# Hyena long convolutions split by even and odd steps, with half-step phases in the tables; imaginary products summed on GpSimd

## The chip, the cores and the metric

The kernel runs on one core of a Trainium2 chip. The metric is the device time of one execution in microseconds (us), as the median of several runs. One execution is also profiled; its trace is where every duration below comes from.

## The reference, cut to what matters

One encoder layer over two sequences, a prompt of 1024 steps and a sample of 512, width 1024, all in float32. Two branches (dilated window attention, and hyena) are gated, merged, projected and normalised. The change touches the hyena branch alone:

```python
u_c = short_conv(u_hy)                 # 3 taps per channel
hv, hx1, hx2 = split(u_c)
filt = _hyena_filters(s, ...)          # (length, 2 orders, forward/backward, 1024)
zz = hx1 * _long_conv(hv, filt[:, 0, 0], filt[:, 0, 1], skip[0])
zz = hx2 * _long_conv(zz, filt[:, 1, 0], filt[:, 1, 1], skip[1])

def _long_conv(z, h_fwd, h_bwd, skip):
    kcirc = concat([h_fwd, 0, h_bwd[:0:-1]])                 # 2 * length
    y = irfft(rfft(z, 2 * length) * rfft(kcirc))[:length]
    return y + z * skip
```

The Fourier transforms are matrix products with tables of cosines and sines. A transform of 1024 points (sequence of 512 steps) is split by radix 8 into four groups of 128 frequencies, called pairs 0 to 3 below, each with a real and an imaginary half.

## The kernel before, in words

The program has three stages that follow one another, each written out by hand for five engines with semaphores. In the first (0 to about 565 us) TensorE projects the hyena inputs (`u_tile`) and, between those tiles, generates the filter taps (`early_pair`, VectorE's `early_filter`); GpSimd adds and subtracts forward and backward taps (`early_sums`) and stores them (tensor `s_sums`, and for the long sequence also all raw taps, `s_taps`). In the second (to about 1335 us) TensorE alternates attention and projections; in spare slots, VectorE and ScalarE turn the stored taps into "pieces" (`piece_first`, `piece_second`, `piece_hi`, `piece_low`), butterflied and split in two float16 halves, and store them in `s_ks`, two slabs for each item. The third does the convolutions (to about 1884 us). After it come the gates, the merge and the output projection.

The convolutions are 12 items, in the order of `ITEMS`. Items 0 to 7 are long ones: 256 channels of the 1024-step sequence, for one of the two orders. Items 8 to 11 are wide ones: 512 channels of the 512-step sequence. A long convolution of 1024 steps is two halves of 512 steps; before the change the halves are the earlier and the later half of the sequence, and three kernel spectra are needed (one for equal halves, two for unlike ones, which come as sum and difference).

For item i the engines do this:

- TensorE: `K`, the second slab's kernel spectra (`filter_dft`, float16 tables, three products for each term); `Z`, the signal's spectra (`signal_dft`, float32), pair by pair into PSUM banks 4 to 7, so that pair 2 reuses the banks of pair 0; `T`, the next item's signal turned to time-major (`to_time`); `I`, the inverse transforms, `I0` to `I3`, one for each pair (`inverse`); `N`, the next item's first slab (`filter_dft` of units 0 to 4).
- VectorE: `product(i)`, pair by pair, real half and imaginary half, from PSUM times the kernel spectrum into the buffers `pq`; then `time_butterfly(i+1)`; then `recombine(i, 0)` and `recombine(i, 1)`, which need all four inverse blocks of their half and write the item's output. Only then `product(i+1)` is started.
- GpSimd: `combine_long(i, p)` for each pair: the sum of the two real products, then from real and imaginary sums the spectrum `yf`, a subtraction and an addition. Its end raises `f_y`, for which `I` of that pair waits.
- ScalarE copies spectra, transposes and inverse blocks out of PSUM.

Each matrix product on float32 operands shows as two records in the trace, each transpose and each float16 product as one.

Of the kernel before, what the change touches and what calls it, by code (L numbers as in the profile page):

```python
# [120 lines left out]
def dft(L):  # L121
# [23 lines left out]
    def ang(c, ks):  # L145
        return 2 * np.pi * (np.outer(n2[c * P:(c + 1) * P], ks) % n) / n

    def iang(ks):
        return 2 * np.pi * (np.outer(ks, n2) % n) / n
# [47 lines left out]
TAB = dft(SS)  # L197
SLAB = SS // 4
LENS = (SP, SS)
KERNEL_TABS = [n for n in range(TAB["fwd"].shape[1] // P)  # L200
               if n in {tab for p in TAB["pairs"] for part in ((0, 2, 3) if p is TAB["pairs"][0] else (0, 1)) for _, _, tab in p[part]}]
# [5 lines left out]
def constants():  # L207
# [3 lines left out]
         "dec0": decay_table(SP), "dec1": decay_table(SS)}  # L211
    c["fwd"], c["inv"] = TAB["fwd"], TAB["inv"]
    c["ident"] = np.eye(P, dtype=np.float32)
    kernel_tab = TAB["fwd"].reshape(P, -1, P)[:, KERNEL_TABS]
# [34 lines left out]
def build(nc, ins, cst, y_p, y_s):  # L249
    dram = {}  # L250
    for name, shape in (("uc", [3 * KD, P, UC_W]), ("og", [3, T, 2, OW]), ("hy", [KD, P, T]),
                        ("hn", [P, KD * HC]), ("taps", [8, P, 8 * 2 * FQ]), ("sums", [16, P, 4 * 2 * FQ]),
                            ("ks", [12, 2, P, 8 * 2 * FQ]), ("brow", [P, HEADS, 3 * BANK]), ("brow1", [HEADS, 3 * BANK])):
        dram[name] = nc.dram_tensor("s_" + name, shape, F32, kind="Internal")
    uc_d, og_d, hy_d, hn_d, brow_d, brow1_d, taps_d, sums_d, ks_d = (
        dram[n].ap() for n in ("uc", "og", "hy", "hn", "brow", "brow1", "taps", "sums", "ks"))
    w_in, w_a, w_h, w_o = ins["w_in"][0], ins["w_branch_a"][0], ins["w_branch_h"][0], ins["w_out"][0]

    with ExitStack() as ctx:
# [57 lines left out]
        f_scale, f_descale, f_negative = (wsc[:, SC + 12 + i:SC + 13 + i] for i in range(3))  # L317
# [67 lines left out]
        odd = part(2 * FQ)  # L385
        iv_early.append(part(BANK))
        iv_u, iv_v, iv_a, iv_b = (hs[:, n, :] for n in range(4))
        yo = hs_words[:, 8 * FQ:12 * FQ]
        iv_long = iv_early + [pq[0][:, BANK * n:BANK * n + BANK] for n in range(4)]
        iv_wide = [pq[x][:, 4 * FQ + BANK * n:4 * FQ + BANK * n + BANK] for x in range(2) for n in range(2)]  # L390
        iv_wide += [kf_words[:, 20 * FQ + BANK * n:20 * FQ + BANK * n + BANK] for n in range(2)] + [hs[:, 6 + n, :] for n in range(2)]
# [24 lines left out]
        def hg16(a, n):  # L416
# [32 lines left out]
        ld_dec, taps_out, sums_out, ld_piece, px_out = (  # L449
            [sem(f"{n}{i}") for i in range(2)] for n in ("ld_dec", "taps_out", "sums_out", "ld_piece", "px_out"))  # L450
# [101 lines left out]
        def filter_units(i):  # L552

            return 9 if wide(i) else 14
# [18 lines left out]
        for i in range(NI):  # L573
# [7 lines left out]
            if i + 1 < NI:  # L581
                tt.append(take(NTILE // 2))
# [2044 lines left out]
```

## Time and profile before

| | before |
|---|---|
| median of 3 runs (lowest, highest) | 2691.35 us (2690.87, 2692.02) |
| the profiled execution's own time, and its span | 2692.71 us, 2690.9 us |
| busy: TensorE, VectorE, ScalarE, GpSimd | 2571.4, 1665.7, 951.5, 454.8 us |
| share of the chain that ended last: TensorE, VectorE, DMA | 84%, 6%, 4% |
| mean granted TensorE clock | 0.983 |

The busy times say how much each engine does in the whole span, not where it is waited for. Records of the engines in one stretch, in order of time, say that; they stand in the section of rows. In a row of windows the columns are: the stretch, its length, then busy time and (count of instructions) of TensorE, of its weight loads, of VectorE, ScalarE and GpSimd, then the granted TensorE clock as a share of its full speed, the busy share of the DMA engines, and GB/s. In a trace PE is TensorE, DVE VectorE, ACT ScalarE, POOL GpSimd.

### The profile page before, as it was taken

The page shows a single profiled execution, that of the slowest core. Times are in us where ns is not written, and L with a number is a line of the kernel's source. Part 1 is how long each engine was busy: PE and PEld are TensorE (multiplying, and loading weights), DVE is VectorE, ACT ScalarE, POOL GpSimd, SP SyncE. Part 2 cuts the span into 40 slices and gives each one's busy share as a digit, 9 for nine tenths or more (in the row PEclk, how much of TensorE's full clock was granted, in tenths as well). Part 3 has the DMA queues.
Part 4 walks back from the last instruction along what each step waited for, and adds up shares of the span by engine and source line. Part 5 has one row for each costly group of instructions (what it writes and reads, how often), then busy time and mean ns, then how long its engine had stood idle before and what let it go on. Part 6 is the DMA issues. An engine that isn't in the chain of part 4 may idle for free.

```text
span 2690.9 us, 35720 instructions
## 1 busy us (share of the span) xinstructions
PE 2571.4 (96%) x14020; PEld 1499.6 (56%) x14020; DVE 1665.7 (62%) x2353; ACT 951.5 (35%) x1803; POOL 454.8 (17%) x446
## 2 busy tenths in 40 slices
PE   6999999999999999999799999899979999999997
PEld 3444443466667767666556666566434444444486
DVE  5656656456767677666479898866883334533543
ACT  5322221245555555555433333232441112311232
POOL 0103235300000000000045353513100000000000
PEclk9999999999999999999799999999999999999999
DMA  5735663433433444434622433526422120110132
GB/s 192 283 104 192 239 237 143 172 112 130 163 133 136 147 153 146 159 124 171 241 89 104 149 144 110 185 110 217 141 84 79 63 78 17 47 32 32 55 95 79
DMA packets 153455, 355.73 MB, mean 132 GB/s; under 512 B 8137, under 2 KB 110773, under 8 KB 146504
## 3 DMA queue, kind: packets, MB, share of 16 engines
q1 hardware_dynamic: 134504, 245.03, 26.8%
q0 software_dynamic: 18640, 102.11, 9.8%
q10 hardware_dynamic: 144, 6.29, 0.7%
q8 instruction: 113, 1.85, 0.3%
q14 instruction: 54, 0.44, 0.1%
HBM read 221.19 MB, written 138.51 MB: 134 GB/s over the span
## 4 chain that ended last, share of the span: by engine, by line
PE 84%; DVE 6%; DMA 4%; issue 2%; ACT 2%; SPq 0%; POOL 0%; DVEq 0%; ACTq 0%; POOLq 0%
PE ps L1283 57%; PE ps L1471 6%; PE ps L1526 6%; PE ps L1464 5%; PE ps L1440 3%; PE ps L1412 2%; PE ps L1425 2%; PE ps L1363 2%; DMA s_og<-mem 2%; DMA mem<-c_dec 1%; PE ps L1544 1%; DVE mem L2447 1%; DMA s_hy<-mem 1%; ACT mem L839 1%; DVE mem L864 1%
## 5 line engine op out<-in xcount | busy, mean ns | idle before, releaser
L1283 PE MATMUL ps<-mem 128*128 128x512 f16 (+1 forms) x9312 | 1747.3, 348 | 19.1 <-DVE mem L864 5.4
L1283 PEld LDWEIGHTS ps<-mem 128*128 128x128 f16 x9312 | 927.8, 102 | 808.8 <-issue 73.0
L839 ACT ACTIVATE mem<-mem 128x2048 f16<-128x2048 f32 (+1 forms) x56 | 108.6, 1940 | 388.7 <-DVE mem L857 388.5
L2148 DVE TENSOR_TENSOR mem<-ps,mem 128x512 f32<-128x512 f32 (+2 forms) x144 | 79.7, 554 | 199.0 <-PE ps L1412 198.4
L1471 PE MATMUL ps<-mem 128*128 128x512 f16 (+1 forms) x1080 | 193.8, 338 | 0.0
L864 DVE SCALAR_TENSOR_TENSOR mem<-mem 128x2048 f16<-128x2048 f32 (+1 forms) x56 | 129.5, 2312 | 78.7 <-ACT mem L839 78.7
L1756 ACT ACTIVATE mem<-ps 128x512 f32<-128x512 f32 (+1 forms) x144 | 72.2, 501 | 283.9 <-PE ps L1425 283.5
L827 POOL PARTITION_ALL_REDUCE mem<-mem x56 | 45.3, 811 | 749.7 <-DVE mem L820 728.6
L1464 PE MATMUL ps<-mem 128*128 128x512 f32 x384 | 169.6, 592 | 1.1 <-DVE mem L2279 1.1
L1526 PE MATMUL ps<-mem 128*128 128x256 f32 x768 | 169.1, 379 | 0.0
L1526 PEld LDWEIGHTS ps<-mem 128*128 128x128 f32 x768 | 144.5, 190 | 19.5 <-issue 0.5
L1471 PEld LDWEIGHTS ps<-mem 128*128 128x128 f16 x1080 | 106.2, 98 | 86.7 <-issue 9.1
L1748 ACT ACTIVATE mem<-mem 128x256 f32<-128x256 f32 (+1 forms) x288 | 129.6, 455 | 43.2 <-DVE mem L2154 42.9
L2204 DVE TENSOR_TENSOR mem<-mem 128x1024 f16<-128x1024 f32 x96 | 117.0, 1219 | 35.2 <-ACT mem L1775 34.6
L1183 POOL DMA_DIRECT2D s_og<-mem x72 | 39.4, 548 | 588.1 <-ACT mem L1764 574.0
L2256 DVE TENSOR_TENSOR mem<-ps,mem 128x1024 f32<-128x1024 f32 x112 | 129.3, 1211 | 9.4 <-PE ps L1464 9.3
L2082 DVE SCALAR_TENSOR_TENSOR mem<-ps,mem 128x512 f32<-128x512 f32 x96 | 67.8, 742 | 104.8 <-PE ps L1363 76.1
L1925 ACT ACTIVATE mem<-ps,mem 128x512 f32<-128x512 f32 x69 | 46.1, 683 | 238.6 <-PE ps L1283 238.6
L820 DVE TENSOR_REDUCE mem<-mem 128x1 f32<-128x2048 f32 (+1 forms) x56 | 123.2, 2202 | 7.2 <-DMA mem<-in_w_in 7.0
L1464 PEld LDWEIGHTS ps<-mem 128*128 128x128 f32 x384 | 72.9, 190 | 83.9 <-issue 79.9
L1440 PE MATMUL ps<-mem 128*128 128x64 f32 x896 | 119.0, 271 | 0.0
L1440 PEld LDWEIGHTS ps<-mem 128*128 128x128 f32 x896 | 114.8, 197 | 0.0
(195 smaller groups left out, 2583.2 us busy)
## 6 DMA issues: line engine op xcount, KB each, us to landing
s_ks<-mem SPq DMA_DIRECT2D x96, 512.0 KB, 2.6
mem<-s_ks SPq DMA_DIRECT2D x23, 2048.0 KB, 8.7
mem<-in_w_in SPq DMA_DIRECT2D x44, 1024.0 KB, 5.5
s_uc<-mem POOLq DMA_DIRECT2D x24, 768.5 KB, 6.0
mem<-s_uc SPq DMA_DIRECT2D x18, 1024.0 KB, 5.9
s_sums<-mem POOLq DMA_DIRECT2D x16, 1024.0 KB, 4.4
s_taps<-mem POOLq DMA_DIRECT2D x8, 2048.0 KB, 8.4
mem<-s_sums SPq DMA_DIRECT2D x32, 512.0 KB, 4.0
```

Source lines behind the costliest of these rows:

```text
L820: dve.tensor_reduce(amax[b % 3], raw_of(b).rearrange("p k c -> p (k c)"), AX.X, ALU.max, apply_absolute_value=True).then_inc(S["w_amax"], 1)
L839: act.activation(w_place(b)[:, 0, 0:chunks(b)], raw_of(b), ACT.Copy, scale=wscale[b % 3]).then_inc(S["w_hi"], 1)
L864: dve.scalar_tensor_tensor(w[:, 1], raw_of(b), wscale[b % 3], w[:, 0], ALU.mult, ALU.subtract).then_inc(S["w_lo"], 1)
L1283: mm = pe.matmul(out, lhs(a, k), rhs(b, k), start=(k == 0 and x == 0), stop=(k == kc - 1 and x == 2))
L1440: mm = pe.matmul(ps[:, 6 + t % 2, c], pt[N % 2][:, x, P * b:P * b + P], vring[:, 2 * v_slot(H, vi // 2) + vi % 2, c], start=(b == 0), stop ...
L1464: mm = pe.matmul(out, ftab[:, P * tab:P * tab + P], a[:, comp, :], start=(x == 0), stop=(x == len(terms) - 1))
L1471: mm = pe.matmul(out, ftab16[:, a, KERNEL_TABS.index(tab), :], slab[:, xs, z, b, j, :], start=(y == 0 and v == 0), stop=(y == len(terms) - ...
L1526: mm = pe.matmul(ps[:, fbank(u), FQ * lane + oc:FQ * lane + oc + w], yf[:, 2 * p + b, FQ * im + c:FQ * im + c + P], itab[:, col:col + w], ...
L1748: act.activation(pr[N % 2][:, x, 0:kw], lg[N % 2][:, x, 0:kw], ACT.Exp, bias=o[:, c:c + 1], accum_out=o[:, c + HH:c + HH + 1]).then_inc(S[ ...
L2148: dve.tensor_tensor(l[:, :, c0:c1], ps[:, 2 + N % 2, :].rearrange("p (x c) -> p x c", x=2)[:, :, c0:c1], bias, ALU.add).then_inc(S["a_bias ...
L2204: dve.tensor_tensor(piece_part(p, z, 1), px_half(p, z if shifted(p) else 1 - z), piece_part(p, z, 0), ALU.subtract).then_inc(S["p_lo"], 1)
L2256: op = dve.tensor_tensor(o.rearrange("p k a c -> p (k a) c"), z.unsqueeze(1).to_broadcast([P, 4, FQ]), k.rearrange("p k a c -> p (k a) c") ...
```

## The change

The long sequence is no longer cut in an earlier and a later half, but in its even and its odd steps. Even and odd outputs then need only two kernel spectra, the one of the even taps and the one of the odd taps; a half step of phase that the odd lane needs is put into its own set of tables (`dft(SS, 1)`), for the signal, the kernel and the inverse. What follows from it in the code:

- `K` of a long item has 4 units of 12 products with 256 columns in place of 9 units of 6 products with 512. `Z` does the same columns as 256 and 256, since the lanes have tables of their own.
- The order of TensorE's and ScalarE's work is written by `order(i)`: `T` comes ahead of `Z2` where the next item is of order 1, and between `I0` and `I1` where not; `K` is two groups.
- In `combine_long` GpSimd also adds the two imaginary products; VectorE did that at the end of `product_long`.
- `recombine` works in place, with more waits between its steps, and writes its output in two operations of 512 elements in place of one of 1024.
- GpSimd forms sums of even and of odd taps, two sets for each long unit in place of one, after the fourth pair of tap tiles in place of the second. Raw taps are not stored any more. All pieces take the short way; the longer one of slab 1 (`shifted`) is gone.
- Tables are larger: float16 tables 28 in place of 15 (1.84 MB, were 0.98), signal tables 26 in place of 17 (1.70 MB, were 1.11), inverse tables 1.70 MB (were 0.85).

```diff
+        def order(i):
+            more = i + 1 < NI
+            stored = more and ITEMS[i + 1][2] == 1
+            turn_next = [("T", i + 1)]
+            out = [] if wide(i) else [("K", (5, 7)), ("Z", 0), ("K", (6, 8)), ("Z", 1)]
+            out += [("Z", p) for p in range(4)] if wide(i) else (turn_next if stored else []) + [("Z", 2), ("Z", 3)]
+            out += (turn_next if stored and wide(i) else []) + [("I", 0)] + (turn_next if more and not stored else []) + [("I", 1)]
+            out += [("N", range(K0_UNITS))] if more and not wide(i) else []
+            out += [("I", 2), ("I", 3)]
...
             def early_sums(u):
-                h, sums = taps_of(u), early_sum[u % 2]
-                pool.wait_ge(S["f_gen_used"], 2 * first_pair(u) + 4)
...
+                pool.wait_ge(S["f_gen_used"], 2 * first_pair(u) + (8 if long else 4))
+                for n in range(SUM0[u], SUM0[u + 1]):
+                    h, sums = taps_of(u), early_sum[n % 2]
+                    if long:
+                        h = h[:, n - SUM0[u]:8:2, :]
...
             def combine_long(i, p):
...
                 nc.gpsimd.tensor_tensor(yf[:, 2 * p:2 * p + 2, :].rearrange("p b c -> p (b c)"), pr[:, 0:4 * FQ], pr[:, 4 * FQ:8 * FQ],
                                         ALU.add).then_inc(S["f_r"], 1)
+                wait_free(pool, uz[i][2 * p + 1])
+                nc.gpsimd.tensor_tensor(pi[:, 0:4 * FQ], pi[:, 0:4 * FQ], pi[:, 4 * FQ:8 * FQ], ALU.add).then_inc(S["f_im"], 1)
...
-                    else:
-                        m = n - K0_UNITS
-                        mm = kernel_spectrum(full, pairs[m][0] if m < 4 else pairs[0][3] if m == 4 else pairs[m - 5][2], second, both)
+                    else:
+                        for x in range(2):
+                            p, im = 2 * ((n - K0_UNITS) % 2) + x, (n - K0_UNITS) // 2
+                            mm = kernel_spectrum(full[:, FQ * x:FQ * x + FQ], 1, p, im, second, im)
...
             def product_long(i, p):
...
-                settle()
-                wait_free(dve, um)
-                pi = pq[2 + p % 2]
-                dve.tensor_tensor(pi[:, 0:4 * FQ], pi[:, 0:4 * FQ], pi[:, 4 * FQ:8 * FQ], ALU.add).then_inc(S["f_im"], 1)
```

What stands on GpSimd for two pairs of a long item, before (the names in brackets are the semaphores waited for: `bank_free` 4 and 6 say that VectorE has done the real products of the pair):

```order
L1191 TENSOR_TENSOR mem<-mem 128x1024 [waits bank_free4]
L1195 TENSOR_TENSOR mem<-mem 128x2x256 [waits f_im,f_r]
L1196 TENSOR_TENSOR mem<-mem 128x2x256
L1191 TENSOR_TENSOR mem<-mem 128x1024 [waits bank_free6]
L1195 TENSOR_TENSOR mem<-mem 128x2x256 [waits f_im,f_r]
L1196 TENSOR_TENSOR mem<-mem 128x2x256
```

And now:

```order
L1198 TENSOR_TENSOR mem<-mem 128x1024 [waits bank_free4]
L1201 TENSOR_TENSOR mem<-mem 128x1024 [waits bank_free5]
L1204 TENSOR_TENSOR mem<-mem 128x2x256 [waits f_im,f_r]
L1205 TENSOR_TENSOR mem<-mem 128x2x256
L1198 TENSOR_TENSOR mem<-mem 128x1024 [waits bank_free6]
L1201 TENSOR_TENSOR mem<-mem 128x1024 [waits bank_free7]
L1204 TENSOR_TENSOR mem<-mem 128x2x256 [waits f_im,f_r]
L1205 TENSOR_TENSOR mem<-mem 128x2x256
```

A second operation of 1024 elements has come between the real sum and the two that make `yf`.

On VectorE, from the last product of a long item to the first steps of its `recombine`, before:

```order
L2266 TENSOR_TENSOR mem<-mem 128x1024 [waits bank_free7,dve_steps]
L2055 TENSOR_TENSOR mem<-mem 128x1024 [waits bank_free3,bank_ready7,bank_free2,dve_steps,bank_free1,bank_free0]
L2056 TENSOR_TENSOR mem<-mem 128x1024
L2059 SCALAR_TENSOR_TENSOR mem<-mem 128x512 [waits dve_steps]
L2060 SCALAR_TENSOR_TENSOR mem<-mem 128x512
L2061 SCALAR_TENSOR_TENSOR mem<-mem 128x512
L2062 SCALAR_TENSOR_TENSOR mem<-mem 128x512
L2329 TENSOR_TENSOR mem<-mem 128x512 [waits bank_free2,bank_free3,f_post,dve_steps]
L2330 TENSOR_TENSOR mem<-mem 128x512
```

And now:

```order
L2256 TENSOR_TENSOR mem<-ps,mem 128x1024 [waits f_y,bank_ready7]
L2256 TENSOR_TENSOR mem<-ps,mem 128x1024
L2077 TENSOR_TENSOR mem<-mem 128x1024 [waits bank_free1,bank_ready7,bank_free0,dve_steps,bank_free3,bank_free2]
L2078 TENSOR_TENSOR mem<-mem 128x1024
L2081 SCALAR_TENSOR_TENSOR mem<-mem 128x512 [waits dve_steps]
L2082 SCALAR_TENSOR_TENSOR mem<-mem 128x512
L2083 SCALAR_TENSOR_TENSOR mem<-mem 128x512
L2084 SCALAR_TENSOR_TENSOR mem<-mem 128x512
L2327 TENSOR_TENSOR mem<-mem 128x512 [waits bank_free0,bank_free1,f_post,dve_steps]
L2329 TENSOR_TENSOR mem<-mem 128x512 [waits dve_steps]
```

The imaginary sum ahead of the butterfly is gone, and the four opening steps of `recombine` wait for one another. The order of product, butterfly and recombine is as it was.

## Rows read from the trace of the kernel before

**Rows 1.** Windows: busy time by engine, one long item, then clock columns.
```profile
1456.05:1502.90 46.85, 46.85 (x222) 30.41 (x220) 42.34 (x51) 16.83 (x30) 22.06 (x14) 1.00 0.37 129
```

**Rows 2.** Timeline of TensorE: start, length, engine, line, shape, count.
```profile
1462.92 1.91 PE L1544 MATMUL ps<-mem 128*128 128x128 f32 x16
1464.66 7.07 PE L1526 MATMUL ps<-mem 128*128 128x256 f32 x32
1471.57 6.06 PE L1471 MATMUL ps<-mem 128*128 128x256 f16 x54
1477.47 7.07 PE L1526 MATMUL ps<-mem 128*128 128x256 f32 x32
1484.38 4.05 PE L1471 MATMUL ps<-mem 128*128 128x512 f16 x18
1488.26 3.60 PE L1464 MATMUL ps<-mem 128*128 128x512 f32 x8
```

**Rows 3.** Timeline of VectorE, the same item; idle time before in brackets.
```profile
1472.92 1.21 DVE L2055 TENSOR_TENSOR mem<-mem 128x1024 f32<-128x1024 f32 x1
1474.06 2.29 DVE L2056 TENSOR_TENSOR mem<-mem 128x1024 f32<-128x1024 f32 x1
...
1483.58 0.69 DVE L2329 TENSOR_TENSOR mem<-mem 128x512 f32<-128x512 f32 x1 [3.76 <-ACT mem L1846]
1484.19 0.68 DVE L2330 TENSOR_TENSOR mem<-mem 128x512 f32<-128x512 f32 x1
...
1485.39 0.68 DVE L2334 TENSOR_TENSOR mem<-mem 128x512 f32<-128x512 f32 x1
1486.11 0.42 DVE L2336 TENSOR_TENSOR mem<-mem 128x256 f32<-128x256 f32 x1
...
1495.62 2.35 DVE L2256 TENSOR_TENSOR mem<-ps,mem 128x1024 f32<-128x1024 f32 x2
```

**Rows 4.** Timeline of GpSimd, the same item and the next one's start.
```profile
1473.14 2.12 POOL L1195 TENSOR_TENSOR mem<-mem 128x512 f32<-128x512 f32 x1 [1.23 <-DVE mem L2266]
1475.22 2.25 POOL L1196 TENSOR_TENSOR mem<-mem 128x512 f32<-128x512 f32 x1
...
1498.05 2.35 POOL L1191 TENSOR_TENSOR mem<-mem 128x1024 f32<-128x1024 f32 x1 [1.15 <-DVE mem L2256]
1501.83 1.27 POOL L1195 TENSOR_TENSOR mem<-mem 128x512 f32<-128x512 f32 x1 [1.43 <-DVE mem L2266]
```

**Rows 5.** Groups by line, VectorE's imaginary sum: count, busy, mean ns, idle.
```profile
L2266 DVE TENSOR_TENSOR mem<-mem 128x1024 f32<-128x1024 f32 x32 | 43.6, 1363 | 3.3
```

**Rows 6.** Timeline of VectorE: first product of items 0, 1, 7 and 8.
```profile
1349.73 2.35 DVE L2256 TENSOR_TENSOR mem<-ps,mem 128x1024 f32<-128x1024 f32 x2 [6.75 <-PE ps L1464]
...
1401.92 2.35 DVE L2256 TENSOR_TENSOR mem<-ps,mem 128x1024 f32<-128x1024 f32 x2
...
1683.01 2.35 DVE L2256 TENSOR_TENSOR mem<-ps,mem 128x1024 f32<-128x1024 f32 x2
...
1731.02 0.68 DVE L2279 TENSOR_TENSOR mem<-ps,mem 128x512 f32<-128x512 f32 x1
```

**Rows 7.** Timeline of TensorE: what followed two idle stretches (item 8; gates).
```profile
1745.60 3.35 PE L1544 MATMUL ps<-mem 128*128 128x128 f32 x16 [5.38 <-DMA mem<-s_uc]
1748.79 13.98 PE L1526 MATMUL ps<-mem 128*128 128x256 f32 x64
...
2018.06 4.45 PE L1283 MATMUL ps<-mem 128*128 128x512 f16 x12 [4.19 <-DVE mem L2401]
```

**Rows 8.** Windows (columns of rows 1): behind the first of those idle stretches.
```profile
1745.60:1747.00 1.40, 1.40 (x7) 1.40 (x8) 0.00 (x0) 0.19 (x1) 0.00 (x0) 0.50 0.98 421
```

**Rows 9.** Chain that ended last, end of the attention stage: start, length.
```profile
1258.61 6.85 DMA s_og<-mem
```

**Rows 10.** Timeline of VectorE, a wait for a filter load in the first stage.
```profile
458.14 0.75 DVE L2082 SCALAR_TENSOR_TENSOR mem<-ps,mem 128x512 f32<-128x512 f32 x1 [14.12 <-DMA mem<-c_dec]
```

**Rows 11.** Windows (columns of rows 1): most of the attention stage.
```profile
600.00:1000.00 400.00, 397.71 (x2763) 276.38 (x2762) 271.82 (x379) 206.14 (x483) 28.72 (x46) 1.00 0.41 142
```

More of the change, by code:

```diff
@@ L194, in dft, with used_tables, table_columns @@
             "inv": np.concatenate(inv, axis=1).astype(np.float32), "pairs": pairs, "units": units}
-TAB = dft(SS)
-SLAB = SS // 4
+TABS = (dft(SS, 0), dft(SS, 1))
 LENS = (SP, SS)
-KERNEL_TABS = [n for n in range(TAB["fwd"].shape[1] // P)
-               if n in {tab for p in TAB["pairs"] for part in ((0, 2, 3) if p is TAB["pairs"][0] else (0, 1)) for _, _, tab in p[part]}]
+def used_tables(half, first, others):
+    pairs = TABS[half]["pairs"]
+    return sorted({(half, tab) for n, p in enumerate(pairs) for part in (others if n else first) for _, _, tab in p[part]})
+SIGNAL_TABS = used_tables(0, (0, 1), (0, 1)) + used_tables(1, (0, 1), (0, 1))
+KERNEL_TABS = used_tables(0, (0, 2, 3), (0, 1)) + used_tables(1, (0, 1), (0, 1))
+INVW = TABS[0]["inv"].shape[1]
+def table_columns(tables):
+    fwd = [t["fwd"].reshape(P, -1, P) for t in TABS]
+    return np.stack([fwd[half][:, tab] for half, tab in tables], axis=1)
 TOK0 = (0, SP)
@@ L564, in take @@
             return [place(next(turns) % 4) for _ in range(n)]
[L566 to L570 removed]
+        def order(i):
[7 more added lines that the diff above has]
+            out += [("I", 2), ("I", 3)]
+            out += [("N", range(0 if wide(i) else K0_UNITS, FILTER_UNITS))] if more and wide(i + 1) else []
+            return out
         tt, uk, uz, ui = [take(NTILE // 2)], [dict(enumerate(take(K0_UNITS)))], [], []
@@ L1552, in _ @@
             for i in range(NI):
-                signal_dft(i)
-                if i + 1 < NI:
-                    to_time(i + 1)
-                inverse(i, (0, 1))
-                if i + 1 < NI and not wide(i):
-                    filter_dft(i + 1, range(K0_UNITS))
-                inverse(i, (2, 3))
-                if i + 1 < NI and wide(i + 1):
-                    filter_dft(i + 1, range(K0_UNITS if not wide(i) else 0, filter_units(i + 1)))
+                for what, x in order(i):
+                    if what == "K":
+                        filter_dft(i, x)
+                    elif what == "Z":
+                        signal_dft(i, x)
+                    elif what == "T":
+                        to_time(x)
+                    elif what == "I":
+                        inverse(i, (x,))
+                    else:
+                        filter_dft(i + 1, x)
             for u in LAST:
```

322 lines of the change are left out of this document (151 added, 171 removed).

## The prediction

> **What bounds the kernel now.** I read the page's busy times first: TensorE is busy for 96% of the span, and the change is about one stage, so I went to that stage. The window over one long item [rows 1] shows TensorE busy for all of its 46.85 us at full clock, VectorE for 42.34, GpSimd for only 22.06. The long item is TensorE's. Then the timelines of the three engines over that item. TensorE's [rows 2] has no gap: `T` 1.74 us (start to start), `I0` and `I1` 6.91, `N` 5.90 for 54 products of 256 columns, `I2` and `I3` 6.91, the first 18 products of `K` 3.88. `K` is 54 products of 512 columns, 11.6 us. VectorE's [rows 3] has one wait, 3.76 us for the copy of an inverse block, and then `recombine` twice, 1483.58 to 1495.62, 12.0 us, and at once the next `product`. So VectorE is close behind, and what it waits for is the inverse of the last pair. GpSimd's [rows 4] starts 2.43 us after the product (1498.05 against 1495.62), and for each pair has one sum of 1024 elements (2.35 us) and two operations of 512 (1.27 each), idle between them while VectorE makes the imaginary sum.
>
> **TensorE in a long item.** `K` becomes 48 products of 256 columns. At 5.90/54 each [rows 2] that is 5.24 us in place of 11.6, so 6.35 less. `Z` is the same columns in twice as many records. `I`'s records have 256 columns too and need 6.91/32 = 0.216 us each, half of `Z`'s 3.44/8 = 0.43, so `Z` stays at 13.75. TensorE's work falls to 40.5 us for an item. Over 8 items that is 51 us, if nothing else is late.
>
> **VectorE in a long item.** It loses 4 sums of 1.36 us on average [rows 5]. `recombine` gets 5 more waits on its own steps, counting the split output. A step without such a wait follows after 0.61 us (1483.58 to 1484.19), one with it after 0.72 (1485.39 to 1486.11) [rows 3], so 0.11 each: 0.55 for each half, and the two are 13.1 us.
>
> **GpSimd in a long item.** This is the part that decides. The imaginary sum has the shape of the real one, so its price is 2.35 us [rows 4]. A pair is now 2.35 + 2.35 + 1.27 + 1.27 and a few hundredths for the wait on itself, 7.3 us, where VectorE needs 4.6 for its products. GpSimd becomes the slower of the two, and pairs queue behind it:
> - product starts at 0; the first real sum starts at 2.4; `yf` is ready for pair 0 at 9.7, pair 1 at 17.0, pair 2 at 24.3, pair 3 at 31.6.
> - VectorE's last imaginary product needs the buffer of pair 1, free at 17.0, so it ends at 19.5. Then VectorE starts the butterfly, while GpSimd still has 12 us to do. The trace shows what that costs [rows 3, 4]: the two 512-element operations under the butterfly took 2.12 and 2.25 us in place of 1.27, and VectorE's 1024-element step took 2.29 where its like took 1.21. Both run at some 0.6 of their speed. Before, 2.5 us of GpSimd's work met the butterfly; now all 4.9 us of the butterfly are met. It stretches to about 8.4, in which GpSimd does 5.0, so 3.4 us are lost. Pair 3 is ready at 35.0.
> - `I3` waits for it: half of it 1.73, then 0.93 to the copy and VectorE's start (the block ended at 1482.65, a quarter of 6.91 before the end of the row that starts at 1477.47; `recombine` started at 1483.58), then 13.1. The next product starts at 50.9.
>
> That loop is closed: the program on VectorE has product, butterfly, recombine in this order, and no product of the next item can go between. TensorE waits in it. `I2` is possible at about 27.7 and done at 31.2, so it stands idle for about 4 us ahead of `I3`.
>
> **The clock.** After an idle stretch of 5.38 us the 16 transposes took 3.2 us where 1.74 is normal [rows 2, 7], and the granted clock read 0.50, the 1.2 GHz level [rows 8]. After 4.19 us idle, 12 products of 512 columns took over 4.3 us, where 18 took 3.88 [rows 2, 7]. An idle stretch of 4 us may thus put `I3`'s first half at half speed, 1.73 us more at most, nothing at least. I take 1.1, since both stretches of this size cost something but such a drop need not fall on the first 1.7 us. The Trainium skill (TensorE: Matmul & The Clock Gate, Part 1: The HAM clock gate) says that an idle TensorE falls to 1.2 GHz and climbs back only by sustained work; taken as holding for each item, it gives the full 1.73, a period of 52.6 and 2726 in all.
>
> With 1.1 the period is 52.0 us, where it was 46.9. From the product of item 1 to that of item 8 were 329.1 us [rows 6], seven periods. Seven times 52.0 is 364: **35 slower**.
>
> **The ends of the stage.** Item 0: `K`'s first group is 24 products of 256 columns, 2.62, where it was 3.88, so product 0 starts 1.3 us earlier than 1349.73. Then GpSimd's chain runs as above, 51 to 52 us, to item 1, where it was 52.2 [rows 6]: about 1.5 gained. Item 8: TensorE stood idle for 5.38 us for the load that `T` of item 9 needs, then turned cold [rows 7]. Now `I0` (3.45) comes first and fills most of that, and `T` runs warmer: **4.5 gained**. The other wide items are TensorE's as before, and VectorE's extra 1.1 us are covered by its waits for inverse blocks there.
>
> **Tables.** The inverse tables are loaded while the last attention tiles wait for stores: the store at 1258.61 took 6.85 us beside that load [rows 9], and the load is twice as long now. Float16 and signal tables add 1.4 MB just ahead of the stage. I give this 1.5 us, between 0 (hidden) and 6 (another store of that length late). It takes back item 0's gain.
>
> **First stages.** GpSimd has 16 more sums of 2.35 us between 200 and 440 us, behind which stand the maxima of weights and stores of `s_uc`. The sums of one unit take 9.4 us, and the maxima are needed only when the block of weights after the current one is due, so this is 0; with that cover gone it would be up to 9.4 us once. The stores of one unit now end later by some microseconds, at the moment when VectorE waits 14.12 us for a load [rows 10]; between 0 and 3, I take 0.5. The short pieces save VectorE about 3.3 us for each of 16 in the attention stage: TensorE is busy there for 397.71 of 400 us [rows 11], so I count nothing.
>
> **Sum.** 2692.7 + 35 - 1.5 - 4.5 + 1.5 + 0.5 = 2723.7 for the profiled kind of execution. The median stands 1.4 lower than the profiled one: **2722**.
>
> **Rivals.**
> - TensorE's saving is paid out: 40.5 us for each item, 8 x 6.35 = 51 and the 4.5 of item 8 less, 2636. Row for it: TensorE is busy for the whole item. It needs GpSimd to be done with pair 3 at 24.5 us after the product's start (40.5 less 13.1, 0.93, 1.73 and a wait), so 5.5 us for a pair. The price of the imaginary sum would have to be 0.6 us. Chance 0.05. The faster side also has the case in which only part is lost.
> - No interference and no cold clock: a period of 47.5, 329.1 becomes 332.5, and the ends give 2691. For it: only four operations in rows 3 and 4 show the interference. Against it: they repeat in each item. Chance 0.06, half of it on either side of no change. The Trainium skill (GPSIMD Engine Reference, Key points) says that GpSimd contends with VectorE's instructions that have two SBUF inputs, which the butterfly's have and the products, one operand in PSUM, have not; the rows agree, since 2.35 was taken beside products. By the same page (Engine selection) an elementwise sum belongs on VectorE, at half the time: 2.46 for 1.23, which would add 0.4 us to a period, 3 in all.
> - The same chain, but TensorE warm all through: 50.9, 2714. Cold for each item: 2726. The forecast's case has both as its ends: warm 0.2, cold each time 0.25, between them 0.34, together 0.79, from 2711 to 2731.
> - More is late: GpSimd slower on the in-place sum, loads of tables or filters seen by TensorE; above 2731, chance 0.10.
>
> **Numbers.** A measurement tells 0.2%, 5.4 us, from no change. Faster 0.08, same 0.03, slower 0.89. The range of 2703 to 2733 has the main case and what lies next to it.
>
> **What the profile after would show.** GpSimd with no idle time between first sum and last addition of an item, about 32.5 us; period of the product 51 to 53; TensorE busy for about 41 of it, a wait on GpSimd's last line ahead of `I3` near 4 us, and a granted clock under 1 there. I would be wrong if that wait is on VectorE or absent, or if the sum takes well under 2.35 us.

## Result, and the profile after

| | before | changed |
|---|---|---|
| median (lowest, highest) | 2691.68 us (2690.87, 2692.55) | 2735.57 us (2723.60, 2738.51) |
| span of the profiled execution | 2690.9 us | 2734.8 us |
| busy: TensorE, GpSimd | 2571.4, 454.8 us | 2554.7, 577.5 us |

The changed kernel is slower, by a ratio of 1.0155 (1.0124 to 1.0185). The forecast was 2722, with a range up to 2733: the measured time lies 13.6 us above the forecast and 2.6 above the range. The direction was right, and so was the chain of waits in a long item; three terms of the sum were too small, one of them, in the first stage, for a reason that the forecast had not seen.

The window over one long item, product to product, answers to [rows 1]:

```profile
1406.29:1459.32 53.03, 45.74 (x249) 37.91 (x247) 45.39 (x49) 16.37 (x28) 31.96 (x16) 0.94 0.27 100
1494.46:1498.00 3.54, 3.54 (x9) 2.82 (x9) 0.00 (x0) 0.00 (x0) 0.00 (x0) 0.50 0.00 0
```

The item takes 53.03 us where it took 46.85. TensorE no longer fills it, the granted clock is 0.94 over the item, and it is 0.50, the 1.2 GHz level, over the first half of the next item's `I3` (second row). So the 45.74 us of busy time are some 42 of work (42.09 in experiment 1, where the clock never fell) and the rest a slow clock.

TensorE over that item, to be held against [rows 2], where no row has an idle time:

```profile
1417.45 3.62 PE L1541 MATMUL ps<-mem 128*128 128x256 f32 x16
1423.54 5.38 PE L1541 MATMUL ps<-mem 128*128 128x256 f32 x16 [2.47 <-POOL mem L1205]
1428.75 6.06 PE L1485 MATMUL ps<-mem 128*128 128x256 f16 x54
1434.65 3.62 PE L1541 MATMUL ps<-mem 128*128 128x256 f32 x16
1441.43 5.24 PE L1541 MATMUL ps<-mem 128*128 128x256 f32 x16 [3.16 <-POOL mem L1205]
1446.50 2.78 PE L1485 MATMUL ps<-mem 128*128 128x256 f16 x24
```

The page's group of that line adds the waits up over all items, the wide ones with it:

```profile
L1541 PE MATMUL ps<-mem 128*128 128x256 f32 x768 | 195.3, 415 | 44.0 <-POOL mem L1205 44.0
```

`I1` and `I3` wait for GpSimd's last line, and both run cold behind the wait, 5.38 and 5.24 us for 16 records that take 3.62 when warm. `I1`'s delay costs nothing, since `I3` waits anyway.

GpSimd over the item answers to [rows 4]:

```profile
1408.73 2.37 POOL L1198 TENSOR_TENSOR mem<-mem 128x1024 f32<-128x1024 f32 x1 [19.80 <-DVE mem L2256]
1411.12 2.36 POOL L1201 TENSOR_TENSOR mem<-mem 128x1024 f32<-128x1024 f32 x1
1413.62 1.27 POOL L1204 TENSOR_TENSOR mem<-mem 128x512 f32<-128x512 f32 x1
1414.85 1.27 POOL L1205 TENSOR_TENSOR mem<-mem 128x512 f32<-128x512 f32 x1
...
1428.15 2.06 POOL L1204 TENSOR_TENSOR mem<-mem 128x512 f32<-128x512 f32 x1
1430.17 2.25 POOL L1205 TENSOR_TENSOR mem<-mem 128x512 f32<-128x512 f32 x1
1432.38 2.80 POOL L1198 TENSOR_TENSOR mem<-mem 128x1024 f32<-128x1024 f32 x1
1435.14 2.80 POOL L1201 TENSOR_TENSOR mem<-mem 128x1024 f32<-128x1024 f32 x1
1438.08 1.53 POOL L1204 TENSOR_TENSOR mem<-mem 128x512 f32<-128x512 f32 x1
1439.57 1.71 POOL L1205 TENSOR_TENSOR mem<-mem 128x512 f32<-128x512 f32 x1
```

Once started, it has no idle time to the end of pair 3. The in-place imaginary sum (L1201) costs 2.36, as the real one. From 1428.15 on, its six operations take longer than at the item's start, by 3.4 us together. VectorE in the same stretch, against [rows 3]:

```profile
1425.77 3.33 DVE L2077 TENSOR_TENSOR mem<-mem 128x1024 f32<-128x1024 f32 x1
1429.01 2.28 DVE L2078 TENSOR_TENSOR mem<-mem 128x1024 f32<-128x1024 f32 x1
1431.33 1.64 DVE L2081 SCALAR_TENSOR_TENSOR mem<-mem 128x512 f32<-128x512 f32 x1
1432.90 2.83 DVE L2082 SCALAR_TENSOR_TENSOR mem<-mem 128x512 f32<-128x512 f32 x1
1435.65 2.84 DVE L2083 SCALAR_TENSOR_TENSOR mem<-mem 128x512 f32<-128x512 f32 x1
1438.41 1.75 DVE L2084 SCALAR_TENSOR_TENSOR mem<-mem 128x512 f32<-128x512 f32 x1
1445.76 0.69 DVE L2327 TENSOR_TENSOR mem<-mem 128x512 f32<-128x512 f32 x1 [5.60 <-ACT mem L1870]
...
1459.32 2.36 DVE L2256 TENSOR_TENSOR mem<-ps,mem 128x1024 f32<-128x1024 f32 x2
```

The butterfly's six steps take 14.4 us, where undisturbed (at item 0) they take 1.22, 1.22 and four times 0.69. Steps of 0.68 show as 2.83: that is one operation of GpSimd's and then their own time. The two halves of `recombine` are 13.56 us, from 1445.76 to the next product.

The second place is in the first stage. Its last wait of TensorE for taps stood at 499.57 before, and stands at 506.52 now. The step that was late, and the gap that it left on TensorE:

```profile
237.09 2.35 POOL L1123 TENSOR_TENSOR mem<-mem 128x1024 f32<-128x1024 f32 x1
...
240.25 4.90 DVE L2109 TENSOR_SCALAR mem<-mem 1x256 f32<-1x256 f32 x1
...
240.34 2.36 POOL L1122 TENSOR_TENSOR mem<-mem 128x1024 f32<-128x1024 f32 x1
242.65 2.34 POOL L1123 TENSOR_TENSOR mem<-mem 128x1024 f32<-128x1024 f32 x1
...
249.13 7.03 PE L1292 MATMUL ps<-mem 128*128 128x512 f16 x24 [4.10 <-ACT mem L1672]
```

This step of one partition by 256 elements runs 16 times. Eight times it took 0.34 us, which is its price alone; the others took 0.65 to 1.95, and two took 4.37 and 4.90. In the kernel before it had been late as well, once by as much (4.36), but TensorE waited 0.61 us at most behind it there. Here the step at 240.25 ended at 245.15, just when GpSimd's sums had ended (244.99). Behind it stand on VectorE the scales of a block of weights, and behind these on ScalarE the block's high half (L849) and the copy (L1672) for which TensorE waited. The gap of 4.10 and the slow clock behind it (7.03 us for 24 records that take 5.35) are 5.8 of the 7.0 us.

Where the time went, from mark to mark ("forecast so far" is the difference that the forecast had at that mark):

| mark | before | changed | difference | forecast so far |
|---|---|---|---|---|
| last wait for taps, first stage | 499.57 | 506.52 | +7.0 | +0.5 |
| product of item 0 | 1349.73 | 1353.60 | +3.9 | +0.7 |
| product of item 1 | 1401.92 | 1406.29 | +4.4 | +0.5 |
| product of item 8 | 1731.02 | 1778.21 | +47.2 | +35.5 |
| span | 2690.9 | 2734.8 | +43.9 | +31.0 |

### The profile page after: what moved, and what is told of

Same layout as the page of the kernel before. It is cut to its first block and busy times, and to the rows that moved or that the text cites. A ratio compares the mean times of both kernels' runs of the same rounds, so it can differ in the third digit from the quotient of the medians.

```text
span 2734.8 us, 36036 instructions
## 1 busy us (share of the span) xinstructions
PE 2554.7 (93%) x14232; PEld 1556.7 (57%) x14232; DVE 1653.9 (60%) x2283; ACT 944.9 (35%) x1787; POOL 577.5 (21%) x494
## 5 line engine op out<-in xcount | busy, mean ns | idle before, releaser
L1292 PE MATMUL ps<-mem 128*128 128x512 f16 (+1 forms) x9312 | 1746.4, 347 | 23.9 <-DVE mem L874 5.5
L849 ACT ACTIVATE mem<-mem 128x2048 f16<-128x2048 f32 (+1 forms) x56 | 108.6, 1940 | 396.9 <-DVE mem L867 396.8
L1541 PE MATMUL ps<-mem 128*128 128x256 f32 x768 | 195.3, 415 | 44.0 <-POOL mem L1205 44.0
L837 POOL PARTITION_ALL_REDUCE mem<-mem x56 | 45.2, 808 | 757.1 <-DVE mem L830 730.4
L1541 PEld LDWEIGHTS ps<-mem 128*128 128x128 f32 x768 | 159.6, 211 | 75.1 <-issue 50.0
L1476 PE MATMUL ps<-mem 128*128 128x256 f32 (+1 forms) x640 | 177.9, 431 | 14.5 <-DVE mem L2256 11.0
L1476 PEld LDWEIGHTS ps<-mem 128*128 128x128 f32 x640 | 120.5, 193 | 64.5 <-issue 44.4
L1870 ACT ACTIVATE mem<-ps 128x512 f32<-128x512 f32 x96 | 57.0, 597 | 288.9 <-PE ps L1541 288.9
L1485 PE MATMUL ps<-mem 128*128 128x256 f16 (+1 forms) x1032 | 140.4, 295 | 0.0
```

The costliest lines, as they stand in the source:

```text
L849: act.activation(w_place(b)[:, 0, 0:chunks(b)], raw_of(b), ACT.Copy, scale=wscale[b % 3]).then_inc(S["w_hi"], 1)
L1292: mm = pe.matmul(out, lhs(a, k), rhs(b, k), start=(k == 0 and x == 0), stop=(k == kc - 1 and x == 2))
L1476: mm = pe.matmul(out, ftab[:, P * n:P * n + P], a[:, comp, :], start=(x == 0), stop=(x == len(terms) - 1))
L1485: mm = pe.matmul(out, ftab16[:, a, n, :], slab[:, xs, z, b, j, :], start=(y == 0 and v == 0), stop=(y == len(terms) - 1 and v == 2))
L1541: mm = pe.matmul(ps[:, fbank(u), FQ * lane + oc:FQ * lane + oc + w], yf[:, 2 * p + b, FQ * im + c:FQ * im + c + P], itab[:, INVW * half + ...
```

## The experiments

"Period" is the time from the product of one long item to that of the next. "Seven items" is from the product of item 1 to that of item 8: 329.1 us before, 371.9 changed.

**1. The imaginary sum back on VectorE.** All else as changed.

```diff
 def combine_long(i, p):
...
-    wait_free(pool, uz[i][2 * p + 1])
-    nc.gpsimd.tensor_tensor(pi[:, 0:4 * FQ], pi[:, 0:4 * FQ], pi[:, 4 * FQ:8 * FQ], ALU.add).then_inc(S["f_im"], 1)
...
 def product_long(i, p):
...
+    settle()
+    wait_free(dve, um)
+    pi = pq[2 + p % 2]
+    dve.tensor_tensor(pi[:, 0:4 * FQ], pi[:, 0:4 * FQ], pi[:, 4 * FQ:8 * FQ], ALU.add).then_inc(S["f_im"], 1)
```

> The changed kernel with one thing undone: the imaginary sum of each long pair is made by VectorE again, at the end of the pair's products, and GpSimd has one sum and two short operations for a pair. Theory 1 (GpSimd's chain of 7.3 us for each pair sets the item): a long item took 53.1 us from product to product. Now VectorE's loop decides: products and sums 24.4, butterfly 5 to 6, then one half of I3 and the copy 2.7 behind the last addition, recombine twice 13.6, together 44.5 to 46 us; seven items gain 50 to 60 us and item 0 about 8, so the time is 2665 to 2685 us, and the wait on GpSimd ahead of I3 falls below 1.5 us. It would be faster than both kernels. Theory 2 (the loss lies in what surrounds the sum: the recombine with more waits, the order of T and K, the larger tables): the period stays above 50 us and the time above 2715 us.

Measured: 2684.74 us, ratio to before 0.9962 (0.9951 to 0.9974). Seven items took 321.8, the plain period (four of the seven) is 45.15, the mean 46.0, and TensorE has no wait ahead of `I3`:

```profile
1404.12:1449.27 45.15, 42.09 (x247) 35.60 (x247) 43.26 (x52) 16.09 (x28) 21.15 (x12) 1.00 0.31 117
```

VectorE is busy for 43.26 of 45.15. Theory 1 holds, theory 2 falls: one operation moved to another engine is all of the loss of the stage, and undone it leaves a stage that is faster than before. The time is at the upper end of what was expected, because here the first stage had the gap twice (at 249.72 and 331.24), and its last wait for taps stood at 512.26.

**2. The imaginary sum alone moved, in the kernel before.**

```diff
 def combine_long(i, p):
...
+    wait_free(pool, uz[i][2 * p + 1])
+    nc.gpsimd.tensor_tensor(pi[:, 0:4 * FQ], pi[:, 0:4 * FQ], pi[:, 4 * FQ:8 * FQ], ALU.add).then_inc(S["f_im"], 1)
...
 def product_long(i, p):
...
-    settle()
-    wait_free(dve, um)
-    pi = pq[2 + p % 2]
-    dve.tensor_tensor(pi[:, 0:4 * FQ], pi[:, 0:4 * FQ], pi[:, 4 * FQ:8 * FQ], ALU.add).then_inc(S["f_im"], 1)
```

> The kernel before with one part of the change alone: GpSimd makes the imaginary sum of each long pair, VectorE does not. Tables, spectra, order and recombine are those of before. Theory 1: the chain on GpSimd has pair 3 ready 35 us after the product's start, then half of I3, the copy and the old recombine of 12.0 us follow, so the period rises from 46.9 to 50 to 52 us, seven times, and the time is 2715 to 2730 us: the sum on GpSimd loses as much without the even and odd split as with it. Theory 2: the period stays near 47 us and the time within 5 us of the kernel before, and the loss needs the other parts.

Measured: 2717.85 us, ratio 1.0091 (1.0075 to 1.0106). The product of item 1 stands at 1399.25 and that of item 8 at 1756.97: 357.7 for seven items, 51.1 each. GpSimd's rows are those of the changed kernel:

```profile
1423.17 2.25 POOL L1198 TENSOR_TENSOR mem<-mem 128x512 f32<-128x512 f32 x1
1425.38 2.80 POOL L1191 TENSOR_TENSOR mem<-mem 128x1024 f32<-128x1024 f32 x1
1428.15 2.79 POOL L1194 TENSOR_TENSOR mem<-mem 128x1024 f32<-128x1024 f32 x1
```

The chain on GpSimd costs 28.6 us here. In the changed kernel seven items cost 14.2 more: there `recombine` is 1.5 longer in each, and here `I3` ran warm in two items, whose period is 49.95.

**3. Work for TensorE in the gap.** The next item's filter spectra are cut in two.

```diff
-            out += [("N", range(K0_UNITS))] if more and not wide(i) else []
-            out += [("I", 2), ("I", 3)]
+            out += [("N", range(0, 3))] if more and not wide(i) else []
+            out += [("I", 2)]
+            out += [("N", range(3, K0_UNITS))] if more and not wide(i) else []
+            out += [("I", 3)]
```

> The changed kernel, with TensorE's filter spectra N of the next item cut in two: three of its five units stay behind I1, two come between I2 and I3. TensorE then has 2.3 us of work in the gap of 3.2 to 4.9 us ahead of I3. Theory 1 (the gap costs twice, by the wait and by the lower clock behind it, the first 16 records of I3 taking 5.2 to 6.7 us where 3.5 is normal): the granted clock stays at its upper level, I3's records take 3.5 us, recombine starts 1.7 us earlier, and the period falls by 1.5 to 2 us from 53.1, the time by 11 to 15 us, to 2720 to 2725. The one run of the changed kernel at 2723.6 would be of this kind. Theory 2 (the clock does not matter since GpSimd sets the end): the period stays above 52.7 and the time within 4 us of 2735.6.

Measured: 2724.32 us (2721.45 to 2728.77), ratio 1.0115 (1.0100 to 1.0130). In items 0, 1, 2 and 5 `I3` ran warm, in the others at least in part cold, as these rows of items 1 and 4 and of VectorE behind them show:

```profile
1436.33 3.69 PE L1543 MATMUL ps<-mem 128*128 128x256 f32 x16 [0.85 <-POOL mem L1207]
1439.12 0.69 DVE L2329 TENSOR_TENSOR mem<-mem 128x512 f32<-128x512 f32 x1 [4.06 <-ACT mem L1872]
...
1591.54 5.38 PE L1543 MATMUL ps<-mem 128*128 128x256 f32 x16 [2.54 <-POOL mem L1207]
1596.02 0.69 DVE L2329 TENSOR_TENSOR mem<-mem 128x512 f32<-128x512 f32 x1 [5.74 <-ACT mem L1872]
```

From `I3`'s start to `recombine` it is 2.79 us warm and 4.48 cold: 1.69 for the clock. The warm items have periods of 51.5, the seven 364.8 (1401.16 to 1765.95), 7.1 less than changed. The price of the clock is as theory 1 has it, but the filler was too short to keep it up each time. In the profiled execution another 4.2 us are won ahead of the product of item 0 (1349.42), since the gap at 249 was absent (last wait for taps at 500.17). So this gap comes and goes, though the first stage is the same code in both: VectorE's small step came at 239.72, while one sum of GpSimd's was running, and took 0.64, where it came at 240.25, 0.09 ahead of the next sum, in the changed kernel. Such a difference is wide enough to hold the changed kernel's one run at 2723.6, though that run has no trace, so this is not shown.

**4. Another form for the small step.**

```diff
-    op = dve.tensor_scalar(h[0:1, 0:FQ], h[0:1, 0:FQ], f_scale[0:1, :], None, ALU.mult)
+    op = dve.scalar_tensor_tensor(h[0:1, 0:FQ], h[0:1, 0:FQ], f_scale[0:1, :], h[0:1, FQ:2 * FQ], ALU.mult, ALU.add)
```

> The changed kernel with one small operation in another form: the last step on row 0 of the first tap tile of each unit, one partition by 256, is a scalar-tensor-tensor with two inputs (times the scale, plus a row of zeros) in place of a tensor-scalar with one input. In the changed kernel this operation took 4.90 us once, at 240.25, beside GpSimd's sums, where it takes 0.34 alone, and TensorE then stood idle for 4.10 us at 249.13. Theory 1 (an operation with one input in memory is held by GpSimd's sums, one with two inputs shares with them and is slowed at most some 1.7 times): it takes under 0.8 us each time, the gap at 249.13 is gone, and the stage ends 4 to 7 us earlier than 506.5 (the last wait of TensorE for VectorE's taps): 2729 to 2732 in all. Theory 2 (VectorE is late there whatever the form, since GpSimd has twice the sums): the operation or the one behind it is as long, and the stage's end moves by less than 2 us.

Measured: 2737.36 us (2729.84 to 2747.22). Theory 1 fell:

```profile
240.65 5.06 DVE L2109 SCALAR_TENSOR_TENSOR mem<-mem 1x256 f32<-1x256 f32 x1
...
249.68 7.80 PE L1292 MATMUL ps<-mem 128*128 128x512 f16 x24 [4.26 <-ACT mem L1672]
```

With two inputs in SBUF as with one, the step waits for both sums. So going to two inputs does not free it, and GpSimd and VectorE do not share at a lower speed either: one waits until the other is done.

**5. The small step with an operand in PSUM.**

```diff
-    chain(dve.tensor_tensor(h[0:1, 0:FQ], src[0:1, 0:FQ], d[0:1, 0, :], ALU.add))
+    chain(dve.tensor_tensor(src[0:1, 0:FQ], src[0:1, 0:FQ], d[0:1, 0, :], ALU.add))
     settle()
-    op = dve.tensor_scalar(h[0:1, 0:FQ], h[0:1, 0:FQ], f_scale[0:1, :], None, ALU.mult)
+    op = dve.tensor_scalar(h[0:1, 0:FQ], src[0:1, 0:FQ], f_scale[0:1, :], None, ALU.mult)
```

> The changed kernel; in the filter taps of the first stage, the first of the two last steps on row 0 writes its sum back to PSUM, and the last one (one partition by 256, times the scale) reads it there. So no step of the pair has all its operands in the SBUF memory. In the changed kernel the last step took 4.90 us at 240.25, and with two inputs in SBUF 5.06 us at 240.65, until two of GpSimd's sums had ended; the step ahead of it, of the same size with an input in PSUM, took 0.35 each of 16 times. Theory 1 (what waits for GpSimd is an operation with all operands in SBUF, whatever its form and size): the last step takes 0.34 to 0.40 us each of 16 times, TensorE has no gap near 249 or 331, and its last wait for the taps, at 506.5 in the changed kernel, comes at 499.5 to 502. The time falls by 4 to 8 us, to 2728 to 2732, and the runs lie closer together. Theory 2 (VectorE is late there for another reason): the gap near 249 stays.

Measured: 2731.91 us (2727.95 to 2735.38), ratio 1.0145 (1.0130 to 1.0160). The groups by line of the first stage, in this kernel and then in that of experiment 4:

```profile
L2109 DVE TENSOR_SCALAR mem<-ps,mem 1x256 f32<-1x256 f32 x16 | 7.6, 473 | 0.6
```

```profile
L2109 DVE SCALAR_TENSOR_TENSOR mem<-mem 1x256 f32<-1x256 f32 x16 | 21.6, 1352 | 0.6
```

0.47 each of 16 times, no gap of TensorE near 249 or 331, and the last wait for taps at 501.34. Theory 1 holds for this step: with its input in PSUM it is not held. By the total time alone the kernels can't be told apart (four runs of each, 2723.60 to 2738.51 before this edit); it is the rows that show it. As a rule for every operation theory 1 is too wide. In the changed kernel VectorE also had steps of one element per partition with all operands in SBUF while a sum of GpSimd's ran, and they took no longer than elsewhere:

```profile
512.07 2.77 POOL L1122 TENSOR_TENSOR mem<-mem 128x1024 f32<-128x1024 f32 x1
...
512.71 0.15 DVE L855 TENSOR_SCALAR mem<-mem 128x1 f32<-128x1 f32 x1
512.89 0.16 DVE L865 RECIPROCAL mem<-mem 128x1 f32<-128x1 f32 x1
```

What the rows show to be held are the steps with two inputs in SBUF, from 256 to 2048 elements, and this step of 256 elements with one. Only a part of the 5.2 us arrives at the product of item 0 (1351.36 where it was 1353.60); the attention stage between has waits of its own.

**6. No butterfly.** For items 1 to 7 VectorE writes one element in place of the butterfly of the next signal, so they are computed from old components.

```diff
-                butterfly_into(signal, tz, "f_bf")
+                if i == 0 or i >= WIDE0:
+                    butterfly_into(signal, tz, "f_bf")
+                else:
+                    dve.memset(signal[0:1, 0, 0:1], 0.0).then_inc(S["f_bf"], 1)
```

> The changed kernel with VectorE's butterfly of the next item's signal left out for items 1 to 7 (a single element is written in its place, so these items are computed from old signal components; only the time is read). Theory 1 (GpSimd's last pairs and the butterfly exclude each other, which makes pair 3 ready at 35.1 us after the product's start where the sum of GpSimd's undisturbed durations gives 31.6): pair 3 is ready at 31.4 to 31.9, the wait ahead of I3 shrinks below 1.5 us, I3's records are at 3.5 us, and the period falls from 53.1 to 48 to 49.7; seven of them take the time from 2735.6 to 2699 to 2711. Theory 2 (GpSimd's operations are simply slower there, or wait for something else, a transfer or the in-place sum): GpSimd's short operations stay above 1.5 us in the last pair, pair 3 is ready after 34, and the time stays within 8 us.

Measured: 2705.93 us, ratio 1.0046 (1.0031 to 1.0060).

```profile
1431.11 2.35 POOL L1198 TENSOR_TENSOR mem<-mem 128x1024 f32<-128x1024 f32 x1
1433.42 2.35 POOL L1201 TENSOR_TENSOR mem<-mem 128x1024 f32<-128x1024 f32 x1
1435.91 1.26 POOL L1204 TENSOR_TENSOR mem<-mem 128x512 f32<-128x512 f32 x1
1437.13 1.26 POOL L1205 TENSOR_TENSOR mem<-mem 128x512 f32<-128x512 f32 x1
...
1438.54 3.69 PE L1541 MATMUL ps<-mem 128*128 128x256 f32 x16 [1.46 <-POOL mem L1205]
```

The product of this item starts at 1406.80, so pair 3 is ready at 31.6 us, as the undisturbed durations add up, and the period is 48.08. Theory 1 holds in place and size: 3.4 us of a period are the butterfly's, and with the shorter gap `I3` is warm, another 1.6.

**7 and 8. Shares for GpSimd.** `ON_GPSIMD` names the pairs whose imaginary sum GpSimd makes: `(0,)` in 7, `(0, 1)` in 8. VectorE makes the others. Both have the row step of experiment 5.

```diff
 def combine_long(i, p):
...
+    if p in ON_GPSIMD:
+        wait_free(pool, uz[i][2 * p + 1])
+        nc.gpsimd.tensor_tensor(pi[:, 0:4 * FQ], pi[:, 0:4 * FQ], pi[:, 4 * FQ:8 * FQ], ALU.add).then_inc(S["f_img"], 1)
...
 def product_long(i, p):
...
+    if p in ON_GPSIMD:
+        return
+    settle()
+    wait_free(dve, um)
+    pi = pq[2 + p % 2]
+    dve.tensor_tensor(pi[:, 0:4 * FQ], pi[:, 0:4 * FQ], pi[:, 4 * FQ:8 * FQ], ALU.add).then_inc(S["f_im"], 1)
```

> The changed kernel with the imaginary sum on GpSimd for pair 0 only, on VectorE for pairs 1 to 3, and with the row step by way of PSUM as in the run before last. With all four sums on VectorE the period was 45.15 us with VectorE busy for 48.0 of 50. Theory 1 (VectorE's loop decides there, and GpSimd is idle at an item's start): VectorE saves 1.4 us, pair 3 is ready near 27.3, the butterfly ends near 30.3, recombine twice 13.6: a period of 43.7 to 44.3. Eight items gain 7 to 11 us and the first stage about 10: 2661 to 2669 us, faster than all so far. Theory 2 (TensorE's 40.5 us and its waits decide): the period stays at 45 and the time near 2675.

> As the run before, but with the imaginary sums of pairs 0 and 1 on GpSimd, those of pairs 2 and 3 on VectorE. By theory 1 the second sum that VectorE gives away costs more than it saves: GpSimd is done with pair 2 at 21.9 us and with the real sum of pair 3 at 24.3, meets the butterfly and has pair 3 ready near 29.5; then 2.7 to recombine and 13.6: a period near 45.8, some 2 us above the run before, and 2673 to 2685 us in all. A rival: VectorE's busy time decides alone, and then this run has the shorter period, near 42.5, and is faster than the run before by 8 to 12 us.

Measured: 2674.28 us, ratio 0.9927 (0.9911 to 0.9944), and 2689.20 us, ratio 0.9990 (0.9980 to 1.0000). Theory 1 missed in both. Its period in 7 was to be about 44 and is 45.79 (322.0 for seven items, as in experiment 1); in 8 it was to be near 45.8 and is 47.43, and the time lies above its 2685. Only the order of the two is as theory 1 had it, so the rival of experiment 8 fell too. The numbers of 7 are near those of its theory 2, but TensorE is busy for only 42.41 us of the 45.80 and VectorE for 44.01, so it is still VectorE that is close to full. That 7 is 10.5 us faster than experiment 1 is the first stage's doing: its last wait for taps stood at 501.36, where it was 512.26. GpSimd's and VectorE's rows of 7, one item:

```profile
1412.15 3.35 POOL L1199 TENSOR_TENSOR mem<-mem 128x1024 f32<-128x1024 f32 x1
...
1418.03 3.35 POOL L1199 TENSOR_TENSOR mem<-mem 128x1024 f32<-128x1024 f32 x1
...
1419.09 3.37 DVE L2082 TENSOR_TENSOR mem<-mem 128x1024 f32<-128x1024 f32 x1
1422.39 2.28 DVE L2083 TENSOR_TENSOR mem<-mem 128x1024 f32<-128x1024 f32 x1
```

GpSimd's real sums now fall on VectorE's imaginary ones and take 3.35 where 2.36 is their price, and the butterfly's first step meets the last of them: 3.37 where it took 1.21 in experiment 1. What VectorE gave away it pays back by waiting; experiment 9 tests this.

**9. The best of it.** All four imaginary sums on VectorE, and the row step by PSUM: the diffs of experiments 1 and 5 together.

> The changed kernel with all four imaginary sums on VectorE, and the row step of the taps by way of PSUM. With the sums on VectorE alone seven items took 321.8 us (before 329.1, changed 371.9), but the first stage's last wait for taps stood at 512.3, where it is 501.3 with the row step by PSUM. Giving pair 0 to GpSimd left seven items at 322.0. Theory 1 (GpSimd's operations and VectorE's with all operands in SBUF exclude each other, so a sum given to GpSimd is paid back by VectorE's other sums waiting): this kernel is as fast as the one with pair 0 on GpSimd, 2671 to 2679 us, seven items in 321 to 323, and the runs lie within 8 us. Theory 2 (pair 0 on GpSimd was a gain hidden by chance): it is 5 us or more slower than 2674.3, above 2679.

Measured: 2674.65 us (2669.76 to 2678.86), ratio 0.9934 (0.9922 to 0.9946), with the span of the profiled run at 2667.9. Seven items took 321.8 (1391.42 to 1713.25). Theory 1 holds, though the runs lie over 9 us and not 8. Together with experiment 7 it is the fastest version here, 17.5 us faster than before. Not all of that is the long items': the profiled execution is 23.0 us shorter than that of the kernel before, of which 11.7 lie between the products of items 0 and 8, 5.2 behind them, and 6.1 ahead of item 0, where executions differ by as much without a known cause.

**10. The row step in the kernel before.** The diff of experiment 5.

> The kernel before with the row step of the taps by way of PSUM and nothing else. There its steps took 13.4 us together for 16, and TensorE waited 0.61 us behind one of them at most. Theory 1 (only the doubled sums of the changed kernel run into this step at a moment that TensorE waits for): the time stays within 3 us of the kernel before, the last wait for taps at 499 to 500. Theory 2 (the step costs both kernels alike): it falls by 5 us or more, below 2687.

Measured: 2692.74 us (2688.03 to 2698.25) beside 2692.18, ratio 0.9999 (0.9990 to 1.0007). The last wait for taps stood at 501.87, where theory 1 had 499 to 500, and the product of item 0 at 1349.88, where it was. Freeing the step gained the kernel before nothing; of the kernels here, only some with the doubled sums had TensorE wait some 4 us behind it.

## Why the prediction was right in direction, and where it failed

The span rose by 43.9 us where 31.0 were forecast. Three terms make up most of the missing 12.9: the clock behind the wait (3.8), the extra sums of the first stage, which had been put at 0 (3.2), and `recombine` (3.2). None of them alone accounts for the error. Only the second is an error of mechanism; the other two are sizes. The rest is small: the hand-over from `I3` to `recombine`, item 0's chain and the end of the stage.

- **TensorE in a long item**: right in that none of the saving was paid out in the changed kernel. The work itself is some 42 us (42.09 of busy time in experiment 1, at full clock) and not 40.5; nothing in the sum hung on it.
- **GpSimd in a long item**: right, to 0.1 us. Forecast were 7.3 for a pair and pair 3 ready at 35.0; `I3` starts at 35.14 (1441.43 less 1406.29). What I said of the way was wrong: not both at 0.6 of their speed, but one after the other. That the 3.4 us lost by GpSimd still came out right is partly luck; the 0.6 came from rows in which the two engines had waited for each other in the same way. The butterfly stretched to 14.4 and not 8.4, which cost nothing, as VectorE waits for `I3` behind it. The Trainium skill (GPSIMD Engine Reference, Key points) names two kinds of VectorE's instructions for this contention, those with two SBUF inputs and those that run in what it calls a 2-port perf mode. For the first kind the trace agrees (2.83 and 2.84 us for steps of 0.69). The small step of the first stage with its one input was held just as long (4.90); whether it ran in such a mode no run here shows. The sum for a period has a slip, too: 35.0, 1.73, 0.93 and 13.1 are 50.8 and not 50.9, 1 us over seven items, and it hid the 0.14 that `I3` was late.
- **The clock**: a term too small. I took 1.1 between 0 and 1.73. From `I3`'s start to `recombine` items 1 to 7 needed 4.33, 4.57, 4.58, 4.07, 4.57, 4.29 and 4.57, mean 4.43, and 2.79 when warm (experiment 3). That is 1.64 an item, and 3.8 us more over seven items than I had taken. The case of cold each time had been given 0.25 and 2726; it is the one that came nearest. In four of the seven items the price was the full one, in items 1, 4 and 6 the clock was at 0.50 for a part of that stretch only (4.33, 4.07 and 4.29). The same wait does not always cost it: ahead of item 0's `I3` TensorE stood idle for 3.74 us in the changed kernel and the 16 records took 5.38, in experiment 5 for 3.75 and they took 3.69. The sentence from the Trainium skill's page TensorE: Matmul & The Clock Gate (Part 1: The HAM clock gate), that an idle TensorE falls to 1.2 GHz, agrees with these rows, in the whole of the stretch or in a part, for each of the seven items.
- **VectorE's recombine**: a term too small. 13.1 were forecast, 13.56 measured, 3.2 us over seven items. The added waits do not all cost 0.11: the third step follows the second after 0.83 (1446.48 to 1447.31), where it was 0.60. The period is then 35.14 + 4.43 + 13.56 = 53.13 in place of 52.0. Seven items rose by 42.8 and not by 35: 7.8 of the 12.9 us.
- **First stages**: the step that failed in kind. I had the extra sums at 0, or up to 9.4 us once, and argued from when the maxima of the weights are due on GpSimd. The stage lost 7.0. The loss is not in GpSimd's queue, but on VectorE, whose small step waited for two of the sums (experiments 4 and 5). Of the 7.0, 3.9 arrived at item 0, where 0.7 were forecast: 3.2 of the 12.9. From the last wait for taps to item 0's product it was 850.2 us before and 847.1 now, and over all the kernels here 843.7 to 850.2; why this part differs was not isolated, and so no run shows what the larger tables cost, for which the forecast had 1.5.
- **The ends of the stage**: item 0's chain was 52.69 us, 0.7 longer than I had counted. From item 8 to the end 3.3 were gained in place of 4.5: `T(9)` still waited 3.24 us for its load, where it had been 5.38.
- **Rivals**: that TensorE's saving would be paid out, and that nothing would interfere, are both refuted by the changed kernel's rows. Experiment 6 without interference shows 48.08 for a period, where that rival had 47.5. By the Trainium skill's GPSIMD Engine Reference (Engine selection) the sum belongs on VectorE; experiment 1 agrees, at 1.2 to 1.4 us for each where GpSimd takes 2.36.

The saving of the split itself is small, too. In experiment 9 a long item takes 45.2 us at its plain period, 46.0 in the mean, where it took 46.85, though TensorE is busy for 4.7 less (42.1): the loop of product, butterfly and recombine on VectorE, 43.3 us busy, is next.

## What to carry to other kernels

Before moving an operation to a less busy engine, write down when its input is ready, its price there, and the whole chain behind it, rather than the engine's share of busy time: GpSimd was at 22 of 47 us and still became the bound. Count every meeting of GpSimd with VectorE operations that have two inputs in SBUF as time taken from one of the two, and look in the trace whether those with one are held as well; where such an operation stands on a chain, give it an operand in PSUM or put it where GpSimd rests. If TensorE is going to stand idle for 3 us and more in each item, the slow clock behind the wait belongs in the sum near its full price (here 1.64 of at most 1.79 us).

## What the hardware showed that I had not expected

GpSimd's operations and VectorE's with two inputs in SBUF took turns, whole operations at a time. So did a step with one input: of one partition by 256 elements, it took 4.90 us (0.34 alone) and ended 0.16 us behind the end of two sums; with two inputs it took 5.06, and with an input in PSUM 0.47 in the same place. VectorE's products, which read PSUM, its memset of 0.27, and its steps of one element per partition (0.15) were never held. Whether the small step waited for one sum or for two hung on some tenths of a microsecond in its start, and the first stage, the same code in the changed kernel and in experiment 3, ended 6.3 us apart by it.
